# Hybrid decoder step on one core: near bias, dt and new-key logits moved into the z projection, page bias and query transposes into the attention steps

### Which function is being tuned?

```python
def mixer_layer(x, pos, attn_fn, conv_prev, h0, g_pre, w_in, conv_w, conv_b, dt_bias, a_log, d_skip, g_ssm, w_out, g_post):
    h = rmsnorm(x, g_pre)
    q, k, v, ga, qi, ki, wi, z, xbc, dt = split_proj(h @ w_in)     # 512 x4, 512, 64, 8, 512, 1024, 8 columns
    qi, ki = apply_rope(qi), apply_rope(ki)
    att = attn_fn(q, k, v, qi, wi * 8 ** -0.5, ki) * jax.nn.silu(ga)
    xbc_c, conv_state = causal_conv(xbc, conv_prev, conv_w, conv_b)
    dtf = jax.nn.softplus(dt + dt_bias)
    y, h_final = ssd_scan(xs, dtf, -jnp.exp(a_log), Bm, Cm, h0)    # chunks of 128
    y = y + d_skip * xs
    ssm = rmsnorm(y * jax.nn.silu(z), g_ssm)
    out = jnp.concatenate([att, ssm], axis=-1) @ w_out
    return x + rmsnorm(out, g_post), k, v, ki, h_final, conv_state

# attn_fn: index scores sum_h relu(qi.ki / 8) * wi, the 256 best keys of each query, then
def attend_selected(q, ksel, vsel, q_pos, sel_pos, rel_bias):
    dist = q_pos[None, :, None] - sel_pos
    bias = jnp.swapaxes(rel_bias[rel_bucket(dist)], -1, -2)
    logits = jnp.einsum('bthd,btkhd->bthk', q, ksel) * (HEAD_DIM ** -0.5) + bias
    probs = jax.nn.softmax(jnp.where(valid, logits, -inf), axis=-1)
    return jnp.einsum('bthk,btkhd->bthd', probs, vsel)
```

### What does the change do?

The near bias, dt with its decays, and the new-key logits with their bias move from the start of the second program into the z projection of the first, with their loads; the eight page-bias products move into the attention steps 14, 16, ..., 28, and the query transposes into the steps before the block that needs them, with only the first two ahead of the steps. The slot transposes go behind channel tile 2 in place of 1. ScalarE copies all transposed probabilities. The gate is loaded and activated in halves, and the wait for the carried states stands one chunk later. Removed code that only reappears elsewhere is cut.

```diff
@@ -259,9 +259,10 @@
...
-        gate = XB[:, 4096:8192].rearrange("p (t n) -> p t n", t=NT)
+        ghalf = [XB[:, a:a + 2048].rearrange("p (t n) -> p t n", t=4) for a in (6144, 4096)]
+        gate = [ghalf[n // 4][:, n % 4, :] for n in range(NT)]
         near = WK[:, 0:2048].rearrange("p (h k) -> p h k", h=H)
-        nearrev, flip = R2[:, 0:2048].rearrange("p (h k) -> p h k", h=H), R2[:, 2048:2176]
+        nearrev, flip = XB[:, 6144:8192].rearrange("p (h k) -> p h k", h=H), R2[:, 5888:6016]
...
@@ -435,7 +454,9 @@
...
-        ACT_BLOCKS = 4
+        QBANK = (4, 6, 7, 7, 7, 7, 7, 7)
+        BIAS_STEPS = range(14, 30, 2)
+        ACT_BLOCKS = NT
...
@@ -533,6 +554,11 @@
                 q_tiles, k_tiles = (proj[a, 0:SEQ, :].rearrange("(t p) n -> p t n", p=P) for a in range(2))
                 sp.dma_start(knat, k_tiles).then_inc(s_k_nat, 16)
                 sp.dma_start(qhalf[0], q_tiles[:, 0:4, :]).then_inc(s_q_nat, 16)
+                sp.dma_start(flip, i["flip"]).then_inc(s_near, 16)
+                for n, src in enumerate(("dt_bias", "a_log", "d_skip")):
+                    sp.dma_start(drow[:, n, :], i[src].to_broadcast([P, H])).then_inc(s_dt_in, 16)
+                for n, dst in ((0, qs_nat), (1, ks_nat), (3, gs_nat)):
+                    sp.dma_start(dst, proj[n, SEQ:ROWS, :]).then_inc(s_sample_in, 16)
...
@@ -552,6 +578,8 @@
                         sp.wait_ge(s_k_T, 4)
                         sp.dma_start(qhalf[1], q_tiles[:, 4:8, :]).then_inc(s_q_nat, 16)
                     if t == 5:
+                        sp.wait_ge(s_k_T, 8)
+                        sp.dma_start(nearrev, bass.AP(gnr.tensor, 0, [[1, P], [384, H], [1, 2 * P]])).then_inc(s_near, 16)
                         store_x(7)
                         sp.wait_ge(s_tails_out, 8)
                         sp.wait_ge(s_x_sample_out, 8)
@@ -816,11 +844,59 @@
...
-                    if ct == 1:
+                    if ct == 2:
                         slot_transposes()
                     if ct >= LAG:
                         for g in range(4 * (ct - LAG), 4 * (ct - LAG) + 4):
                             slot_rows(g)
+
+                def sample_transposes():
+
+                    pe.wait_ge(s_sample_in, 48)
+                    pe.wait_ge(s_tails_out, 8)
+                    for a, src in enumerate((qs_nat, ks_nat, gs_nat)):
+                        for c in range(4):
+                            ins = pe.transpose(ps[:, 7, (4 * a + c) * NS:(4 * a + c + 1) * NS], src[:, c * P:(c + 1) * P], ident[0:NS, 0:NS])
+                    ins.then_inc(s_sample_T, 1)
+
+                def near_flip():
+
+                    pe.wait_ge(s_near, 32)
+                    pe.wait_ge(s_k_T_out, 8)
+                    pe.wait_ge(s_own_digits, 1)
+                    for a in range(4):
+                        ins = pe.matmul(ps[:, 3 + a, :], flip, XB[:, 6144 + 512 * a:6656 + 512 * a], start=True, stop=True)
+                    ins.then_inc(s_near_T, 1)
+
+                def new_logits():
+
+                    pe.wait_ge(s_sample_out, 3)
+                    pe.wait_ge(s_gates_T, 1)
+                    for c in range(4):
+                        dst = ps[0:NS, 7, 0:2 * P].rearrange("k (q h) -> k q h", h=H)[:, :, 2 * c:2 * c + 2]
+                        ins = pe.matmul(dst, kTs[:, c, :], qblk[:, c, :, :], start=True, stop=True)
+                    ins.then_inc(s_new_logits, 1)
+
+                def new_logits_T():
+
+                    pe.wait_ge(s_new_logits_out, 1)
+                    for grp in range(2):
+                        pe.transpose(ps[:, 7, 256 + NS * grp:256 + NS * grp + NS], Lnew[:, grp * P:(grp + 1) * P], ident[0:NS, 0:NS])
+                    for grp in range(2):
+                        a, _ = small_at("rep")
+                        ins = pe.matmul(ps[:, 7, 320 + 64 * grp:320 + 64 * grp + NS + 1], small[:, a + grp * P:a + (grp + 1) * P], nm33[:, :],
+                                        start=True, stop=True)
+                    ins.then_inc(s_new_logits_T, 1)
+
+                def decay_sums():
+
+                    pe.wait_ge(s_adt, 2)
+                    pe.wait_ge(s_bank, 46)
+                    for n, lhsT in enumerate((upto, after, ones)):
+                        pe.matmul(ps[:, 0, 64 * n:64 * n + 64], lhsT[:, 0:P], Adt[:, 0:NT, :].rearrange("p t h -> p (t h)"), start=True, stop=True)
+                    for n, name in enumerate(("upto_s", "after_s")):
+                        ins = pe.matmul(ps[0:NS, 0, 192 + H * n:192 + H * n + H], sm(name), Adt[0:NS, NT, :], start=True, stop=True)
+                    ins.then_inc(s_decay_sums, 1)
...
@@ -830,11 +906,18 @@
                     pe.wait_ge(s_bank, 36 + t + 1)
                     if t == NT:
                         sample_rows(t % 3, W[:, 1], s_proj)
+                        new_logits_T()
+                        decay_sums()
                         continue
                     for k in range(KT):
                         ins = pe.matmul(ps[0:m, t % 3, :], hT[:, k, t * P:t * P + m], W[:, 1, k, :],
                                         start=(k == 0), stop=(k == KT - 1))
                     ins.then_inc(s_proj, 1)
+                    if t == 6:
+                        sample_transposes()
+                    if t == 7:
+                        near_flip()
+                        new_logits()
                     if t in (1, 3, 5):
                         a = 4 * (8 - LAG) + 2 * (t - 1)
                         for g in range(a, a + 4):
@@ -1014,6 +1097,27 @@
                         k_evac(2 * t - 3)
                     if t == 2:
                         conv_silu(7)
+                    if t == 3:
+                        act.wait_ge(s_dt_dve, 3)
+                        nc.scalar.activation(Adt[:, :, :], Adt[:, :, :], ACT.Exp, scale=-1.0).then_inc(s_dt_act, 1)
+                        nc.scalar.activation(drow[:, 1, :], drow[:, 1, :], ACT.Exp).then_inc(s_dt_act, 1)
+                        act.wait_ge(s_dt_act, 1)
+                        nc.scalar.activation(Adt[:, :, :], Adt[:, :, :], ACT.Ln, bias=1.0).then_inc(s_dt_act, 1)
+                    if t == 6:
+                        act.wait_ge(s_sample_T, 1)
+                        for b in range(2):
+                            nc.scalar.mul(qblk[64 * b:64 * b + 64, :, :, b],
+                                          ps[64 * b:64 * b + 64, 7, 0:4 * NS].rearrange("p (c q) -> p c q", c=4), float(DH) ** -0.5).then_inc(s_sample_out, 1)
+                        nc.scalar.copy(kTs[:, :, :], ps[:, 7, 4 * NS:8 * NS].rearrange("p (c q) -> p c q", c=4)).then_inc(s_sample_out, 1)
+                        nc.scalar.activation(gTs[:, :, :], ps[:, 7, 8 * NS:12 * NS].rearrange("p (c q) -> p c q", c=4), ACT.Silu).then_inc(s_gates_T, 1)
+                    if t == 7:
+                        act.wait_ge(s_near_T, 1)
+                        for a in range(2):
+                            nc.scalar.copy(near[:, 4 * a:4 * a + 4, :].rearrange("p h k -> p (h k)"),
+                                           ps[:, 3 + 2 * a:5 + 2 * a, :].rearrange("p a k -> p (a k)")).then_inc(s_near_out, 1)
+                act.wait_ge(s_decay_sums, 1)
+                nc.scalar.activation(EX.rearrange("p a t h -> p (a t h)"), ps[:, 0, 0:192], ACT.Exp).then_inc(s_decays, 1)
+                nc.scalar.activation(EXs.rearrange("p a h -> p (a h)"), ps[0:NS, 0, 192:192 + 2 * H], ACT.Exp).then_inc(s_decays, 1)
 
             @block.vector
             def _(dve):
@@ -1220,6 +1324,50 @@
...
+                hb = [P, NT + 1, H]
+
+                def dt_begin():
+
+                    V.memset(ones, 1.0).then_inc(s_adt, 1)
+                    dve.wait_ge(s_dt_in, 48)
+                    V.tensor_tensor(dtf[:, :, :], DTR[:, :, :], drow[:, 0:1, :].to_broadcast(hb), ALU.add).then_inc(s_dt_dve, 1)
+                    dve.wait_ge(s_dt_dve, 1)
+                    V.scalar_tensor_tensor(Adt[:, :, :], dtf[:, :, :], -1.0, dtf[:, :, :], ALU.mult, ALU.max).then_inc(s_dt_dve, 1)
+                    V.tensor_scalar(dtf[:, :, :], dtf[:, :, :], 0.0, None, ALU.max).then_inc(s_dt_dve, 1)
+
+                def dt_end():
+
+                    dve.wait_ge(s_dt_act, 3)
+                    dve.wait_ge(s_dt_dve, 3)
+                    V.tensor_tensor(dtf[:, :, :], dtf[:, :, :], Adt[:, :, :], ALU.add).then_inc(s_dt_dve, 1)
+                    dve.wait_ge(s_dt_dve, 4)
+                    V.tensor_scalar(Adt[:, :, :], dtf[:, :, :], -1.0, None, ALU.mult).then_inc(s_dt_dve, 1)
+                    dve.wait_ge(s_dt_dve, 5)
+                    V.tensor_tensor(Adt[:, :, :], Adt[:, :, :], drow[:, 1:2, :].to_broadcast(hb), ALU.mult).then_inc(s_adt, 1)
+
+                def new_bias():
+
+                    nb3 = nbias.rearrange("k (q h) -> k q h", h=H)
+                    nt3 = ntmp.rearrange("k (q h) -> k q h", h=H)
+                    for d in range(TD):
+                        dst = nb3 if d == 0 else nt3
```

(221 more changed lines are left out.)

39 lines of the change are left out of this document (3 added, 36 removed).

### What does the profiler show before the change?

The page is one execution under the profiler, slowest core; times in us unless marked ns, Lnnn a source line. Parts: engine busy times, 40 slices in busy tenths (PEclk is TensorE's granted clock), DMA queues, the critical chain, the costliest instruction groups (busy, mean ns, idle before and its releaser), DMA issues. The chain is left out here.

```text
span 1205.7 us, 13658 instructions
## 1 busy us (share of the span) xinstructions
PE 1018.7 (84%) x4655; PEld 544.8 (45%) x4655; DVE 797.3 (66%) x1645; ACT 448.4 (37%) x747; POOL 262.7 (22%) x271
## 2 busy tenths in 40 slices
PE   1899758899999998799999666767875999699997
PEld 0677314444444444345445233444554553364442
DVE  1512795689889899968993459988786575632332
ACT  4112653355666564144445055533342211301000
POOL 0000000000000000023322518865441587000000
PEclk9999898999999999999999776988899999879999
DMA  8100303101221302033002556754339566452211
GB/s 276 71 4 5 140 5 140 70 36 43 103 81 68 107 35 99 1 140 106 37 36 90 131 180 188 201 139 116 107 104 281 179 183 193 163 185 70 70 40 39
DMA packets 66693, 128.41 MB, mean 107 GB/s; under 512 B 10356, under 2 KB 27180, under 8 KB 66116
## 3 DMA queue, kind: packets, MB, share of 16 engines
q1 hardware_dynamic: 55108, 85.31, 21.1%
q0 software_dynamic: 11520, 42.29, 11.8%
HBM read 103.23 MB, written 24.35 MB: 106 GB/s over the span
## 5 line engine op out<-in xcount | busy, mean ns | idle before, releaser
L763 PE MATMUL ps<-WA,hT 128*128 128x512 f32 x512 | 220.8, 593 | 0.2 <-ACTq L927 0.2
L1163 DVE TENSOR_SCALAR_CACHE_REDUCE R<-scores,bracket 128x384 f16<-128x384 f32 (+2 forms) x192 | 169.0, 943 | 1.1
L763 PEld LDWEIGHTS ps<-WA,hT 128*128 128x128 f32 x512 | 97.0, 190 | 121.4 <-issue 121.1
L591 POOL TENSOR_TENSOR WK<-WK,pt 128x512 f16<-128x512 f16 x32 | 46.2, 1456 | 386.5 <-DVE WK L1207 386.5
L945 ACT ACTIVATE XB<-XB,bracket 32x4100 f16<-32x4100 f32 x32 | 118.6, 3707 | 0.0
L814 PE MATMUL ps<-hT,WA 128*128 128x512 f32 x256 | 114.0, 601 | 0.0
L1485 POOL DMA_INDIRECT hT<-in_cache_v,row_index x64 | 69.3, 1083 | 30.5 <-issue 13.3
L814 PEld LDWEIGHTS ps<-hT,WA 128*128 128x128 f32 x256 | 48.1, 193 | 57.8 <-issue 57.6
L1485 POOL DMA_INDIRECT hT<-in_cache_k,row_index x64 | 67.6, 1057 | 20.3 <-POOLq L1271 9.5
L654 PE MATMUL ps<-WA,hT 128*128 128x296 f32 x256 | 66.6, 420 | 0.4 <-ACT hT L864 0.4
L2217 DVE TENSOR_SCALAR rope_sb<-rope_sb 128x1 f32<-128x1 f32 (+2 forms) x11 | 1.7, 153 | 96.1 <-ACT R L1961 94.7
(11 more groups left out here) (382 smaller groups left out, 1720.0 us busy)
## 6 DMA issues: line engine op xcount, KB each, us to landing
WA<-in_w_in SPq DMA_DIRECT2D x7, 2048.0 KB, 8.7
XB<-in_x_prompt SPq DMA_DIRECT2D x16, 512.0 KB, 7.9
out_proj<-QIT SPq DMA_DIRECT2D x32, 256.0 KB, 2.0
QIT<-out_proj SPq DMA_DIRECT2D x32, 256.0 KB, 3.7
XB<-out_proj SPq DMA_DIRECT2D x6, 1024.0 KB, 9.2
xbc_t<-R SPq DMA_DIRECT2D x8, 528.0 KB, 2.8
out_y_prompt<-R SPq DMA_DIRECT2D x8, 512.0 KB, 2.9
XB<-xbc_t SPq DMA_DIRECT2D x1, 2560.0 KB, 12.0
```

The costliest lines, as they stand in the source:

```text
L591: nc.gpsimd.tensor_tensor(OBV[par][:, 1, :, :].rearrange("p c (b t) -> p c b t", t=TD), OB[par].rearrange("p c (b t) -> p c b t", t=TD), p ...
L763: ins = pe.matmul(ps[0:m, t % 3, :], hT[:, k, t * P:t * P + m], W[:, buf, k, :], start=(k == 0), stop=(k == KT - 1))
L1163: V.tensor_scalar(junk[:, offs[n]:offs[n] + L], SC[:, offs[n]:offs[n] + L], mid[:, k:k + 1], None, ALU.is_ge, ALU.add, accum_out=cnt[:, k: ...
```

### How long did it take before?

| | us |
|---|---|
| median of 3 runs | 1207.72 |
| lowest and highest | 1204.0 and 1210.6 |
| profiled execution, own time | 1207.56 |
| its span | 1205.7 |

### What did the forecast say?

Where the change acts, serial hand-overs were taken to bound the kernel. Minus 12 us around the barrier, minus 7 in blocks 4 to 7, minus 5 for carried states: 1207.7 - 24 = 1184 us, range 1172 to 1199 in 8 of 10.

### Faster or slower?

Change in run time: -1.3%.

| | before | after |
|---|---|---|
| median, us | 1205.98 (4 runs, 1204.0 to 1210.6) | 1189.75 (4 runs, 1188.8 to 1194.0) |
| ratio, 95% interval | 1 | 0.9867 (0.9827 to 0.9906) |
| span of the profiled execution | 1205.7 | 1192.2 |

A forecast was written before the change was run, and what follows sets the result against it.

The forecast's parts named there:

- The stretch behind the barrier: Between barrier and first softmax: only gathers and mask addition remain, first logits some 12 us after the barrier, gain 22 us.
- The moved work is paid in the first program: Under the z projection, where TensorE is full: 3.7 us for the flip plus an estimated 6 to 7 us.
- part of 6 to 7 us: In the z projection: estimated cost of transposes, new-key logits, decay sums, the hand-over from VectorE and the last exponentials.
- the strongest way to the other side: In the first program: later slot transposes delay VectorE's selection stage, ending it over 20 us later; early gathers starve; 1214 us.
- Blocks 4 to 7 gain 7 us: Attention steps of blocks 4 to 7: TensorE then paces at about 6.3 us a pair instead of 6.9, minus 7 us.
- The waits of 23 us: In blocks 4 to 7: VectorE's waits on TensorE before its copies of probabilities, which the change removes.
- the 13.5 us: In blocks 4 to 7: the copies of probabilities that VectorE loses.
- The page bias costs VectorE 1.15 us in each of eight steps: In the attention steps: VectorE gains the page bias's one-hot comparisons, about 1.15 us in each of eight steps.
- The wait for the carried states is worth 5 us: Before the first values: the wait moves behind one chunk of TensorE work; state load 5.6 us, gain 5 us.

### Why was the prediction right in its number and wrong in its terms?

The kernel was forecast at 1184 us, between 1172 and 1199; it took 1189.75. The direction and the range held. The sum held by luck: a gain of ScalarE's copies far above the forecast and two costs that were put at nothing, the page bias in the steps and the slot transposes, nearly cancel.

**The main cause of the gain is that ScalarE takes over all copies of transposed probabilities.** Done alone on the kernel before, it takes 25.1 us away (1182.45 us for 1207.51 us, ratio 0.981), more than the whole change does (16 us). **What keeps the change small is the page bias inside the attention steps**, which gives 20 us back: with it and the query transposes put back in front the changed kernel takes 1169.92 us, and with six of its eight rounds left out (a round is four one-hot comparisons on VectorE and eight matmuls on TensorE; the result then lacks the page bias of most sample rows) 1169.99 us.

- *The stretch behind the barrier shrinks by 22 us, since only GpSimd's gathers are left ahead of the masks.* Right: 35.0 us became 11.1, and the first logits waited for GpSimd's mask. But taking out the page bias and the query transposes bought little. With both put back there the first logits came 9.0 us later, since they run in part under GpSimd's ten microseconds of gathers. Of these, block 0 gave 5.3 us back, because the query rows that VectorE otherwise waits for had landed by then. Inside the steps the page bias cost 3.9 us in block 3 and 18.7 us in blocks 4 to 7.
- *The moved work is paid in the first program, about 10 us.* The size was near, 13.1 us, the content was not. TensorE paid 4.8 us: the flip of the near-bias table with the new-key logits, 3.9 us, and 0.9 us of transposes. The tail behind the z projection, taken as part of 6 to 7 us, was free: from the sample rows' matmuls to the next program it took 4.6 us in both kernels; decays and exponentials ran beside the store and the barrier that the stretch ended with anyway.
- *The other 8.3 us were named only as the strongest way to the other side, as a delay of over 20 us in VectorE's selection stage.* The slot transposes, one channel tile later, hold the DMA issue order for a store; ScalarE waited 15.6 us for it and channel tile 4 (counted from 0) started 8.2 us late. Put back alone, they take 10.5 us off by the medians (1179.24 us) and 13 us by the ratios. That belonged in the sum, not in the tail of the range.
- *Blocks 4 to 7 gain 7 us, because TensorE then paces at 6.3 us a pair of heads instead of 6.9.* The net was near, 5.0 us, and both parts were wrong. The working does not come out either: 0.6 us on 16 pairs is 9.6 us and not 7, and a pair took 7.1 us before (113.1 us for 16). Without VectorE's copies a pair takes 5.5 us (88.7 us for 16), not 6.3. TensorE's matmuls had run at a mean granted clock of 0.84 to 0.93; when VectorE no longer stood between the transposes and the next logits, the clock was 1.00 in blocks 5 to 7 and the logits' matmuls of 512 columns fell from 766 to 630 ns on average. Of the 24.4 us, 11.3 us are TensorE's busy time and 13.1 us its idle time. The waits of 23 us ahead of VectorE's copies were read in the rows and then left out of the sum. The copies themselves were read too low: the 13.5 us are those of 512 columns alone, with the narrower ones they are 18.5 us.
- *The page bias costs VectorE 1.15 us in each of eight steps, and the time nothing of its own.* It cost 3.3 us a round on average. Three things add up: four comparisons at 0.67 us on average instead of 0.35, 0.6 to 1.1 us of matmuls between the transposes and the logits that VectorE waits for next, and a granted clock of 0.83 and 0.89 where it was 1.00. The first two came to about 1.6 us a round in blocks whose clock was the same with and without it (24.1 us with one round for 22.5 us, both at 1.00); blocks 5 and 6 of the changed kernel, whose clock fell, paid 8.3 and 6.0 us for two. A finer division was not measured.
- *Block 0 was taken as unchanged.* It became 3.6 us longer. VectorE waited 2.2 and 3.4 us for two broadcast query rows issued behind loads of values and gate, 1 MB each; with the rows issued first the block is 3.6 us shorter, though the time, 1188.88 us, does not tell it.
- *The wait for the carried states is worth 5 us.* Right in kind, low in size: alone, on the kernel before, the later wait takes 8.8 us off (1199.16 us for 1207.98 us).

By the differences of ratios, on 1208 us: ScalarE's copies -23, the states -9, the slot transposes +13, page bias and query transposes in the steps +20. They sum to +2, and the change made -16; so about -18 us are left for the near bias, dt, decays and new-key logits. That remainder was not run alone, and the terms need not add up exactly. The traces show less: with page bias and query transposes in front the first logits come 20.0 us behind the barrier instead of 35.0, and TensorE pays 4.8 us ahead of it, so some 10 us. Where the rest lies stays open. Nor were the good parts run together.

### What carries over to other kernels?

In a loop where two engines take turns, count the work of an engine and its idle wait together: here, taking 18 us of copies out made the loop 24 us shorter, and putting about 1 us of work on each engine in cost 1.6 us where the clock held and 3 to 4 us where it fell. A serial preamble is cheap when another engine needs the time anyway; price it by what the first consumer waits for, not by its length. When a step moves in one engine's order, look at what stands behind it in the DMA issue order.

### What did the runs show of the hardware that was not expected?

The granted clock of TensorE was lower in the loops in which it waited more for other engines. In blocks 5 to 7 it was 1.00 (2.4 GHz throughout) with neither VectorE's copies nor the page bias in the loop, and 0.84 to 0.93, a mix of 2.4 and 1.2 GHz, with the copies. TensorE has the same instructions in the same order in these two kernels, and over blocks 4 to 7 it is busy 75.0 us and idle 13.7 us without the copies, and busy 86.3 us and idle 26.8 us with them. So more waiting went together with slower matmuls, and both cost time; that the waits lowered the clock is inferred, not shown. With two rounds of the page bias the clock was 0.83 and 0.89 in blocks 5 and 6, with one round in block 5 it was 1.00, as in block 7 with the matmuls of one round. Block 4 had 0.92 or 0.93 with and without the page bias. What decides between these was not measured.

A comparison of 128x256 on VectorE took a median of 349 ns, at most 555, ahead of the steps, and a median of 745 ns, at most 2158, inside them. The key logits' multiplications of 128x512 went from 741 to 1019 ns on average when VectorE's copies left the loop and it became shorter.

A broadcast query row of 256 KB, issued at 695.57 us behind two loads of 1 MB, was what VectorE waited for until 708.54 us. The Trainium skill (DMA: Bandwidth & Descriptors, section "Queues, rings and completion order") says that each DMA engine consumes descriptors in ring order; the traces agree in that the block became 3.6 us shorter when the first two rows were issued ahead of the loads.
